# Reordering the arms of TensorE's branches in an expert loop: wide forms first, turns ascending

## The chip, the cores and the metric

One Trainium2 chip, one core of it. The metric is device time in microseconds (us) of one execution of the whole program; lower is better. Engines are named as in the profile: PE is TensorE (PEld its weight loads), DVE is VectorE, ACT is ScalarE, POOL is GpSimd, SP is SyncE, which here issues all transfers.

## What is computed

One layer of a hybrid encoder on 256 tokens of width 1024, all in float32: a combined projection, differential attention beside a Hyena convolution, an output projection, and then a mixture of experts, which takes most of the time. Its core, from the reference:

```python
logits = tok @ router_w + router_b                 # 32 experts, the top 4 of each token
g = jnp.minimum(xb @ w_gate[e] + b_gate[e], SWIGLU_LIMIT)
u = jnp.clip(xb @ w_up[e] + b_up[e], -SWIGLU_LIMIT, SWIGLU_LIMIT)
a = (u + 1.0) * (g * jax.nn.sigmoid(SWIGLU_ALPHA * g))
return a @ w_down[e] + b_down[e]                   # weighted and added to the token's sum
```

A gated embedding add and a final norm follow. Each expert has three matrices of 1024x1024, 12.6 MB together; they are read once each, and no expert without tokens is read.

## The kernel before

**Blocks.** The tokens of an expert are cut into blocks of up to 64 slots. A block is *narrow* if it is the last of its expert and has at most 32 tokens, else *wide*. The number of blocks and their kinds come from the data, so the expert part is a loop over `b` with branches on values that PE's sequencer loads from a small table: `loaded` (how far the weights must have landed), `turn_` (0, 1 or 2, below) and `narrow`. With this input there are 36 blocks: 11 wide and 25 narrow. In order (W wide, N narrow, the turn behind it) the first eighteen are W0 W0 N1 N2 W0 N0 N1 N2 N0 W1 W2 N2 N0 W1 W1 N2 N0 N1; the last six are W2 W2 W0 N1 N2 N0. They are called b0, b1, ... below.

**Weights.** An expert's weights come in six chunks `c` of 2 MB: 0 to 3 are halves of `w_gate` and `w_up`, 4 and 5 halves of `w_down`. They lie in a ring of nine places; which six an expert uses is its turn, the rank of the expert modulo 3. SP issues the transfers in order. Before the issue of a chunk it waits for the semaphore `used`, which PE raises when it has multiplied with a chunk whose place is wanted (L352 and L310 in the loops of SP), and for the last transfer with the same semaphore `d_w[c]` (L351).

**One pass of PE's loop** for block `b`, in order: `scatter` of block b-1 (L954); transposes of the selection (L1046) and, between two parts of the `gather` of block b+1 (L944), of the activations (L1054 narrow, L1059 wide); a wait for ACT's copies of the transposed tiles; the down product of block b (`down_narrow` L999, or `down` L1008); three table loads for block b+1; its biases (`open_biases_narrow` L980, or `open_biases` L964); and its gate and up products (`gate_up_narrow` L988, or `gate_up` L972). Block 0's gate and up products stand ahead of the loop, in straight code.

**The branches.** The place of a chunk in the ring must be fixed in an instruction, so each product stands in the program six times: twice (kinds) three times (turns). A copy is called an *arm*, the three of a kind a *group*. An arm that isn't wanted is passed by a taken branch (a *skip*), and a whole group by one. One product of float32 is two matmuls and two weight loads in the profile, so a down arm of 16 products is 64 instructions and a gate arm of 32 products is 128. Only PE has such arms for the products; ACT and DVE branch on the kind alone.

Of the kernel before, what the change touches and what calls it, by code (L numbers as in the profile page):

```python
# [46 lines left out]
CHUNKS = 6  # L47
# [26 lines left out]
def build(nc, a, out):  # L74
    with ExitStack() as ctx:
# [3 lines left out]
        def sem(name):  # L79
            return ctx.enter_context(nc.semaphore(name))  # L80
# [29 lines left out]
        wslot = [ring[:, c].rearrange("p (j n) -> p j n", j=4) for c in range(9)]  # L110
# [133 lines left out]
        d_w = [sem(f"d_w{c}") for c in range(CHUNKS)]  # L244
# [6 lines left out]
        s = {n: sem("s_" + n) for n in names}  # L251
# [10 lines left out]
        def slot_of(turn, c):  # L262

            return PLACES[3 * THIRDS[turn][c // 3] + c % 3]
# [351 lines left out]
        def _(pe):  # L616
# [332 lines left out]
            def scatter(done=None):  # L949

                for i in range(TI):
                    for hh in range(2):
                        r = slice(64 * hh, 64 * hh + 64)
                        m = pe.matmul(ps[2 * i + hh][:], selT[r, P * i:P * i + P], y[r, :],  # L954
                                      start=False, stop=False, skip_group_check=True)
                    if done is not None:
                        m.then_inc(done, 1)

            def open_biases():

                for bk in (4, 5):
                    for hh in range(2):
                        at = D * (bk - 4) + 512 * hh
                        pe.matmul(ps[bk][64 * hh:64 * hh + 64, :], onehot, bias3[:, at:at + 512], start=True, stop=False)  # L964

            def gate_up(c, w):

                bk = 4 + c % 2
                for j in range(4):
                    k = 4 * (c // 2) + j  # L970
                    for hh in range(2):
                        m = pe.matmul(ps[bk][64 * hh:64 * hh + 64, :], xg[:, SLOTS * k:SLOTS * k + SLOTS],  # L972
                                      w[:, j, 512 * hh:512 * hh + 512], start=False, stop=k == KD - 1)
                m.then_inc(s["used"], 1)

            def open_biases_narrow():

                for q in range(4):
                    at = 512 * q
                    pe.matmul(ps[4][NARROW * q:NARROW * q + NARROW, :], onehot[:, 0:NARROW], bias3[:, at:at + 512],  # L980
                              start=True, stop=False)
# [21 lines left out]
            def down(c, w):  # L1003

                for j in range(4):
                    at = P * j + SLOTS * (c - 4)
                    for hh in range(2):
                        m = pe.matmul(ps[7][64 * hh:64 * hh + 64, :], actT[:, at:at + SLOTS], w[:, j, 512 * hh:512 * hh + 512],  # L1008
                                      start=c == 4 and j == 0, stop=c == 5 and j == 3)
                m.then_inc(s["used"], 1)  # L1010
# [20 lines left out]
            with pe.Fori(0, NB, LAP) as lap:  # L1031
                with pe.If(lap * CHUNKS <= blocks):
                    with pe.Fori(lap, lap + LAP) as b:
                        with pe.If(b * CHUNKS <= blocks):

                            loaded = pe.value_load(table[0:1, bass.ds(b + TB, 1)], min_val=0, max_val=16 * NX)
                            turn_ = pe.value_load(table[0:1, bass.ds(b + TR, 1)], min_val=0, max_val=2)
                            narrow = pe.value_load(table[0:1, bass.ds(b + TN, 1)], min_val=0, max_val=1)
                            with pe.If(b >= 1):
                                pe.wait_ge(s["ye"], b * CHUNKS)  # L1040
                                scatter()

                            pe.wait_ge(s["sel"], b + 2)
                            pe.wait_ge(s["g"], b + 1)
                            for i in range(TI):
                                m = pe.transpose(ps[4][:, P * i:P * i + P], selw[:, i], ident)  # L1046
                            m.then_inc(s["sT"], 1)

                            gather(range(AHEAD))

                            pe.wait_ge(s["a"], b + 1)
                            with pe.If(narrow >= 1):
                                for j in range(4):
                                    m = pe.transpose(ps[5][:, SLOTS * j:SLOTS * j + SLOTS], act[0:SLOTS, j:512:4],  # L1054
                                                     ident[0:SLOTS, 0:SLOTS])
                                m.then_inc(s["aTt"], 1)
                            with pe.If(narrow <= 0):
                                for j in range(4):
                                    m = pe.transpose(ps[5][:, P * j:P * j + P], act[:, j:512:4], ident)  # L1059
                                m.then_inc(s["aTt"], 1)  # L1060

                            gather(range(AHEAD, KD))
                            pe.wait_ge(s["sTs"], b + 1)
                            pe.wait_ge(s["aTe"], b + 1)
                            with pe.If(narrow >= 1):
                                for t in (2, 1, 0):
                                    with pe.If(turn_ == t):
                                        for c in range(4, CHUNKS):
                                            pe.wait_ge(d_w[c], loaded + 16)
                                            down_narrow(c, wslot[slot_of(t, c)])  # L1070
                                pe.wait_ge(s["gxs"], b + 1)
                            with pe.If(narrow <= 0):
                                for t in (2, 1, 0):
                                    with pe.If(turn_ == t):
                                        for c in range(4, CHUNKS):
                                            pe.wait_ge(d_w[c], loaded + 16)
                                            down(c, wslot[slot_of(t, c)])
                                pe.wait_ge(s["gxs"], b + 1)
                            with pe.If(b * CHUNKS + 1 <= blocks):
                                loaded_ = pe.value_load(table[0:1, bass.ds(b + (TB + 1), 1)], min_val=0, max_val=16 * NX)  # L1080
                                turn_n = pe.value_load(table[0:1, bass.ds(b + (TR + 1), 1)], min_val=0, max_val=2)
                                narrow_n = pe.value_load(table[0:1, bass.ds(b + (TN + 1), 1)], min_val=0, max_val=1)
                                pe.wait_ge(s["gxs"], b + 2)
                                pe.wait_ge(s["onehot"], b + 2)
                                with pe.If(narrow_n >= 1):
                                    open_biases_narrow()
                                    for t in (2, 1, 0):
                                        with pe.If(turn_n == t):
                                            for c in (0, 2):
                                                pe.wait_ge(d_w[c], loaded_ + 16)  # L1090
                                                pe.wait_ge(d_w[c + 1], loaded_ + 16)
                                                gate_up_narrow(c, wslot[slot_of(t, c)], wslot[slot_of(t, c + 1)])
                                    pe.wait_ge(s["gxs"], b + 1)
                                with pe.If(narrow_n <= 0):
                                    open_biases()
                                    for t in (2, 1, 0):
                                        with pe.If(turn_n == t):
                                            for c in range(4):
                                                pe.wait_ge(d_w[c], loaded_ + 16)
                                                gate_up(c, wslot[slot_of(t, c)])  # L1100
                                    pe.wait_ge(s["gxs"], b + 1)
                            pe.wait_ge(s["gxs"], b + 1)

# [8 lines left out]
            turn_ = pe.value_load(table[0:1, TS + NE:TS + NX], min_val=0, max_val=2)  # L1112
# [508 lines left out]
```

## Time and profile before

| | us |
|---|---|
| median of 3 runs (1159.69 to 1160.98) | 1160.5 |
| the profiled execution's own time | 1161.84 |
| its span, first to last instruction | 1160.0 |
| PE busy | 957.3 (83%) |
| ACT busy | 256.4 (22%) |
| DVE busy | 248.8 (21%) |
| the 16 DMA engines busy, as a share of the span | 86.6% |

The profile is of one execution; its own time is 1.84 us more than its span. PE's busy time counts a matmul that runs at the lower clock as longer. The granted clock is given as a share of 2.4 GHz: 0.50 in a row is the level of 1.2 GHz. A stretch of the span is given by its two ends in us. In a timeline row the bracket at the end says how long the engine sat idle ahead of it and what ended that; `issue` is time in which the engine waited for nothing that the profile shows, as when its sequencer is branching, loading a value or waiting for instructions.

### The profile page before, as it was taken

Reading aid. Unit: us, or ns where it says so; the run is one execution under the profiler, and the core shown is the slowest. Engines: PE = TensorE matmul, PEld = TensorE weight load, DVE = VectorE, ACT = ScalarE, POOL = GpSimd, SP = SyncE. Lnnn points to the kernel's source line nnn. Section 1 sums busy time; section 2 is a strip of 40 time slices with the busy share of each in tenths; the row PEclk is TensorE's granted clock in tenths of the full one; section 3 lists DMA queues with packets and bytes.
Section 4 is the critical chain, followed back from the end, with each engine's and each line's share of the span. In section 5 each row is a group of like instructions: output and inputs, shape, how many; then the busy total and the mean of one; then the engine's idle time right before and its main releaser. Section 6 shows DMA issues by size and latency. Waiting matters only on the chain.

```text
span 1160.0 us, 19327 instructions
## 1 busy us (share of the span) xinstructions
PE 957.3 (83%) x6682; PEld 423.8 (37%) x6683; DVE 248.8 (21%) x575; ACT 256.4 (22%) x393; POOL 30.7 (3%) x18
## 2 busy tenths in 40 slices
PE   7999999898987788899876766687666668999686
PEld 6677644333333233343332222232222223433232
DVE  2332764112121111211121111111101101111124
ACT  3123213113123111221221111121111111222114
POOL 0050102000000000000000000000000000000000
PEclk9999999899999899999997887898878889999989
DMA  9961325199999999998999999999999999999950
GB/s 326 364 243 73 115 126 218 46 414 431 427 389 428 428 431 427 429 429 365 426 429 428 430 426 430 429 428 430 427 430 428 428 430 427 431 427 428 431 219 37
DMA packets 35371, 420.65 MB, mean 363 GB/s; under 512 B 4951, under 2 KB 6264, under 8 KB 10648
## 3 DMA queue, kind: packets, MB, share of 16 engines
q1 hardware_dynamic: 35352, 420.38, 86.6%
q8 instruction: 14, 0.23, 0.1%
q14 instruction: 5, 0.04, 0.0%
HBM read 419.31 MB, written 1.05 MB: 362 GB/s over the span
## 4 chain that ended last, share of the span: by engine, by line
DMA 48%; PE 46%; issue 3%; DVE 2%; ACT 1%; SPq 0%; DVEq 0%; ACTq 0%
DMA ring<-in_w_up 46%; PE bank L972 9%; PE bank L988 6%; PE bank L1008 5%; PE bank L657 5%; PE bank L954 3%; PE bank L999 2%; PE bank L1124 2%; PE bank L824 2%; PE bank L944 2%; PE bank L646 1%; DMA ring<-in_w_down 1%; PE bank L706 1%; PE bank L796 1%; DMA cols<-in_cols 1%
## 5 line engine op out<-in xcount | busy, mean ns | idle before, releaser
L988 PE MATMUL bank<-ring,work 128*32 128x512 f32 x1600 | 231.0, 734 | 108.1 <-DMA ring<-in_w_up 106.7
L972 PE MATMUL bank<-ring,work 128*64 128x512 f32 x704 | 159.2, 604 | 13.2 <-DMA ring<-in_w_up 5.7
L988 PEld LDWEIGHTS bank<-ring,work 128*32 128x32 f32 x1600 | 64.3, 131 | 258.4 <-issue 257.6
L1478 DVE TENSOR_SCALAR work<-bank 64x512 f32<-64x512 f32 x25 | 17.1, 683 | 454.9 <-PE bank L988 454.9
L954 PE MATMUL bank<-work 64*128 64x512 f32 x288 | 73.5, 628 | 25.3 <-issue 25.2
L999 PE MATMUL bank<-ring,work 128*32 128x512 f32 x800 | 91.0, 595 | 3.4 <-issue 3.0
L972 PEld LDWEIGHTS bank<-ring,work 128*64 128x64 f32 x704 | 50.4, 139 | 113.8 <-issue 92.3
L583 ACT ACTIVATE work<-work 64x512 f32<-64x512 f32 x25 | 15.8, 631 | 332.8 <-DVE work L1479 332.8
L1008 PE MATMUL bank<-ring,work 128*64 128x512 f32 x352 | 78.0, 595 | 7.3 <-issue 6.3
L944 PE MATMUL bank<-small,work 128*128 128x64 bf16 x1776 | 72.5, 199 | 0.8 <-DVE small L1371 0.8
L657 PE MATMUL bank<-ring 128*128 128x256 f32 x320 | 71.4, 381 | 0.0
L944 PEld LDWEIGHTS bank<-small,work 128*128 128x128 bf16 x1776 | 69.6, 118 | 3.4 <-DVE small L1371 1.6
L657 PEld LDWEIGHTS bank<-ring 128*128 128x128 f32 x320 | 60.2, 190 | 11.6 <-issue 3.8
L954 PEld LDWEIGHTS bank<-work 64*128 64x128 f32 x288 | 26.4, 189 | 74.1 <-issue 74.1
L1463 DVE TENSOR_SCALAR work<-bank 128x512 f32<-128x512 f32 x11 | 7.6, 692 | 213.4 <-PE bank L972 213.3
L591 ACT COPY work<-bank 128x512 f32<-128x512 f32 x36 | 21.1, 585 | 137.0 <-PE bank L1008 70.0
L589 ACT ACT_TABLE_LOAD x36 | 46.2, 1283 | 0.6
L1008 PEld LDWEIGHTS bank<-ring,work 128*64 128x64 f32 x352 | 25.1, 137 | 51.6 <-issue 50.3
L999 PEld LDWEIGHTS bank<-ring,work 128*32 128x32 f32 x800 | 24.0, 109 | 49.8 <-issue 49.4
L576 ACT ACTIVATE work<-work 128x512 f32<-128x512 f32 x11 | 6.9, 630 | 157.2 <-DVE work L1463 157.2
L583 ACT ACT_TABLE_LOAD x25 | 32.1, 1283 | 19.2 <-issue 19.2
L1473 DVE TENSOR_SCALAR work<-cols,rt,wb 128x128 f32<-128x128 f32 x50 | 15.1, 344 | 65.1 <-PE bank L944 65.1
(270 smaller groups left out, 707.7 us busy)
## 6 DMA issues: line engine op xcount, KB each, us to landing
ring<-in_w_gate SPq DMA_DIRECT2D x62, 2048.0 KB, 28.8
ring<-in_w_up SPq DMA_DIRECT2D x62, 2048.0 KB, 29.2
ring<-in_w_down SPq DMA_DIRECT2D x62, 2048.0 KB, 29.2
ring<-in_w_in SPq DMA_DIRECT2D x5, 2048.0 KB, 18.1
ring<-in_w_out SPq DMA_DIRECT2D x1, 4096.0 KB, 17.2
ring<-in_w_ple_gate SPq DMA_DIRECT2D x2, 2048.0 KB, 30.6
ring<-in_w_in SPq DMA_DIRECT2D x2, 1024.0 KB, 9.5
h<-in_x SPq DMA_DIRECT2D x2, 512.0 KB, 3.9
```

Of the source, the lines that this page charges most:

```text
L583: sc.activation(sg[0:SLOTS], g[0:SLOTS], ACT.Sigmoid, scale=ALPHA).then_inc(s["sg"], 1)
L589: sc.copy(xg, ps[6][:]).then_inc(s["gxs"], 1)
L591: sc.copy(y, ps[7][:]).then_inc(s["ye"], CHUNKS)
L657: m = pe.matmul(half(6 + b, c), w, aT[:, k], start=k == 0, stop=k == KD - 1)
L824: m = pe.matmul(ps[(0, 2, 6, 7)[n]][:], mixT[:, k, P * (n // 2):P * (n // 2) + P], wout[:, k, 512 * (n % 2):512 * (n % 2) + 512], start=k ...
L944: m = pe.matmul(ps[6][:, SLOTS * k:SLOTS * k + SLOTS], tok3[n][:, i, 512 * (k // 4) + k % 4:512 * (k // 4) + 512:4], sel[:, i], start=i + ...
L954: m = pe.matmul(ps[2 * i + hh][:], selT[r, P * i:P * i + P], y[r, :], start=False, stop=False, skip_group_check=True)
L972: m = pe.matmul(ps[bk][64 * hh:64 * hh + 64, :], xg[:, SLOTS * k:SLOTS * k + SLOTS], w[:, j, 512 * hh:512 * hh + 512], start=False, stop=k ...
L988: m = pe.matmul(ps[4][NARROW * q:NARROW * q + NARROW, :], xg[:, SLOTS * k:SLOTS * k + NARROW], (wg, wu)[q // 2][:, j, 512 * (q % 2):512 * ...
L999: m = pe.matmul(ps[7][NARROW * q:NARROW * q + NARROW, :], actT[:, at:at + NARROW], w[:, j, 512 * hh:512 * hh + 512], start=c == 4 and j < ...
L1008: m = pe.matmul(ps[7][64 * hh:64 * hh + 64, :], actT[:, at:at + SLOTS], w[:, j, 512 * hh:512 * hh + 512], start=c == 4 and j == 0, stop=c ...
L1124: m = pe.matmul(ps[n][:], hT[:, k, P * i:P * i + P], wpg[k // 4][:, k % 4, 512 * hh:512 * hh + 512], start=k == 0, stop=k == KD - 1)
```

## The change

In PE's loop, both places where the two kinds stand behind each other are written in the other order (wide group first, narrow group second), and each group's arms stand with turns 0, 1, 2 instead of 2, 1, 0. No instruction is added or taken away, no wait is changed, and the conditions exclude each other, so each block runs the same matmuls.

```diff
+                            with pe.If(narrow <= 0):
+                                for t in range(3):
+                                    with pe.If(turn_ == t):
+                                        for c in range(4, CHUNKS):
+                                            pe.wait_ge(d_w[c], loaded + 16)
+                                            down(c, wslot[slot_of(t, c)])
+                                pe.wait_ge(s["gxs"], b + 1)
                             with pe.If(narrow >= 1):
-                                for t in (2, 1, 0):
+                                for t in range(3):
                                     with pe.If(turn_ == t):
...
                                             down_narrow(c, wslot[slot_of(t, c)])
                                 pe.wait_ge(s["gxs"], b + 1)
-                            with pe.If(narrow <= 0):
-                                for t in (2, 1, 0):
-                                    with pe.If(turn_ == t):
-                                        for c in range(4, CHUNKS):
-                                            pe.wait_ge(d_w[c], loaded + 16)
-                                            down(c, wslot[slot_of(t, c)])
-                                pe.wait_ge(s["gxs"], b + 1)
```

The same is done with `open_biases` and `gate_up` against `open_biases_narrow` and `gate_up_narrow`, on `narrow_n` and `turn_n`.

PE's instructions at the start of the down products, the first arm of the first group (`bank` is an accumulator bank, `ring` the weights, `work` the activations; 64x512 is the wide form, 32x512 the narrow one):

```order
 L1067 COMPARE_AND_BRANCH
 L1069 REGISTER_ALU
-L999 MATMUL bank<-ring,work 32x512 x16
+L1008 MATMUL bank<-ring,work 64x512 x16
 L1067 UNCONDITIONAL_BRANCH
```

The wide arms now stand where the narrow ones stood, and the other way round; the first arm of a group was that of turn 2 and is now that of turn 0.

PE's instructions at the start of the gate and up products, right behind the three table loads, before the change:

```order
L1085 COMPARE_AND_BRANCH
L980 MATMUL bank<-bias,rt 32x512 x4
L1088 COMPARE_AND_BRANCH
L1090 REGISTER_ALU
L988 MATMUL bank<-ring,work 32x512 x32
L1088 UNCONDITIONAL_BRANCH
```

and with the change:

```order
L1085 COMPARE_AND_BRANCH
L964 MATMUL bank<-bias,rt 64x512 x4
L1088 COMPARE_AND_BRANCH
L1090 REGISTER_ALU
L972 MATMUL bank<-ring,work 64x512 x32
L1088 UNCONDITIONAL_BRANCH
```

A wide block's biases stood behind three narrow arms of 32 products, and its turn 0 arm behind two wide ones more, as the last of the loop; both now stand at the front.

PE's instructions at the end of the loop, the last arm of the last group, the loop's own branches, and the first load behind it, before the change:

```order
L1099 REGISTER_ALU
L972 MATMUL bank<-ring,work 64x512 x32
L1097 UNCONDITIONAL_BRANCH
L1094 UNCONDITIONAL_BRANCH
L1034 UNCONDITIONAL_BRANCH
L1033 ISA
L1033 COMPARE_AND_BRANCH
```

and with the change:

```order
L1098 REGISTER_ALU
L988 MATMUL bank<-ring,work 32x512 x32
L1096 UNCONDITIONAL_BRANCH
L1093 UNCONDITIONAL_BRANCH
L1034 UNCONDITIONAL_BRANCH
L1033 ISA
L1033 COMPARE_AND_BRANCH
```

A wide turn 0 block ran off the end of its arm into the loop's end; it now passes two wide arms and the whole narrow group on its way there.

## Rows read from the trace of the kernel before

**Rows 1.** The page: the span, and bytes moved in 40 equal slices of it.

```profile
span 1160.0 us, 19327 instructions
...
GB/s 326 364 243 73 115 126 218 46 414 431 427 389 428 428 431 427 429 429 365 426 429 428 430 426 430 429 428 430 427 430 428 428 430 427 431 427 428 431 219 37
```

**Rows 2.** Stretches: length, busy us of PE, PEld, DVE, ACT, POOL, clock, DMA, GB/s.

```profile
192.00:231.00 39.00, 35.59 (x198) 14.71 (x196) 6.27 (x22) 6.62 (x8) 0.00 (x0) 0.87 0.08 29
...
320.40:323.00 2.60, 2.60 (x28) 0.72 (x24) 0.00 (x0) 0.10 (x1) 0.00 (x0) 1.00 0.51 113
323.00:528.60 205.60, 175.11 (x1418) 69.77 (x1412) 34.33 (x81) 45.37 (x62) 0.00 (x0) 0.97 1.00 427
528.60:533.00 4.40, 4.40 (x24) 1.53 (x22) 0.00 (x0) 1.28 (x1) 0.00 (x0) 1.00 0.31 67
533.00:1117.00 584.00, 443.90 (x3544) 169.97 (x3542) 83.16 (x194) 112.28 (x153) 0.00 (x0) 0.90 1.00 427
```

**Rows 3.** SP's timeline: the three issues that end a pause of the transfers.

```profile
230.53 0.33 SPq L310 DMA_DIRECT2D ring<-in_w_up  x1
...
321.64 0.33 SPq L352 DMA_DIRECT2D ring<-in_w_up  x1
...
531.44 0.33 SPq L352 DMA_DIRECT2D ring<-in_w_up  x1
```

**Rows 4.** PE's timeline, 205 to 263 us: start, us, line, count, idle before.

```profile
213.53 7.09 PE L1008 MATMUL bank<-ring,work 128*64 128x512 f32 x32 [0.55 <-issue]
220.44 0.61 PE L964 MATMUL bank<-bias,rt 96*64 96x512 bf16 x4
223.92 16.87 PE L972 MATMUL bank<-ring,work 128*64 128x512 f32 x64 [2.86 <-issue]
240.71 1.99 PE L954 MATMUL bank<-work 64*128 64x512 f32 x8
...
262.29 1.99 PE L954 MATMUL bank<-work 64*128 64x512 f32 x8 [1.33 <-issue]
```

**Rows 5.** A stretch of that L972, columns as in rows 2.

```profile
223.90:229.80 5.90, 5.88 (x14) 1.73 (x16) 0.00 (x0) 0.00 (x0) 0.00 (x0) 0.50 0.02 6
```

**Rows 6.** Instruction packets in 217:217.5, 220.5:221, 224.1:224.6, 227.5:228, 231:1120: packets, MB, share.

```profile
q8 instruction: 1, 0.02, 16.6%
q8 instruction: 1, 0.02, 16.8%
q8 instruction: 1, 0.02, 11.5%
q8 instruction: 1, 0.02, 12.8%
q14 instruction: 1, 0.01, 0.0%
```

**Rows 7.** Straight code between two packets of queue q8, columns as in rows 2.

```profile
119.20:161.30 42.10, 41.21 (x128) 23.13 (x127) 32.29 (x46) 11.41 (x24) 3.52 (x3) 1.00 0.42 165
```

**Rows 8.** PE's timeline in later passes, columns as in rows 4.

```profile
253.92 7.04 PE L988 MATMUL bank<-ring,work 128*32 128x512 f32 x64
...
290.11 0.62 PE L964 MATMUL bank<-bias,rt 96*64 96x512 bf16 x4 [1.35 <-issue]
290.88 13.95 PE L972 MATMUL bank<-ring,work 128*64 128x512 f32 x64
...
310.72 7.09 PE L1008 MATMUL bank<-ring,work 128*64 128x512 f32 x32 [0.93 <-issue]
...
331.10 3.64 PE L999 MATMUL bank<-ring,work 128*32 128x512 f32 x32 [0.32 <-issue]
335.30 0.40 PE L980 MATMUL bank<-bias,rt 96*32 96x512 bf16 x4 [0.55 <-issue]
...
375.06 0.40 PE L980 MATMUL bank<-bias,rt 96*32 96x512 bf16 x4 [1.12 <-issue]
...
456.68 7.09 PE L1008 MATMUL bank<-ring,work 128*64 128x512 f32 x32 [0.40 <-issue]
...
472.57 1.99 PE L954 MATMUL bank<-work 64*128 64x512 f32 x8 [1.60 <-issue]
```

**Rows 9.** PE's timeline, the last block's second half of gate and up.

```profile
1097.55 4.94 PE L988 MATMUL bank<-ring,work 128*32 128x512 f32 x32 [6.14 <-DMA ring<-in_w_up]
```

More of the change, by code:

```diff
@@ L1084, in _ @@
                                 pe.wait_ge(s["onehot"], b + 2)
+                                with pe.If(narrow_n <= 0):
+                                    open_biases()
+                                    for t in range(3):
+                                        with pe.If(turn_n == t):
+                                            for c in range(4):
+                                                pe.wait_ge(d_w[c], loaded_ + 16)
+                                                gate_up(c, wslot[slot_of(t, c)])
+                                    pe.wait_ge(s["gxs"], b + 1)
                                 with pe.If(narrow_n >= 1):
                                     open_biases_narrow()
-                                    for t in (2, 1, 0):
+                                    for t in range(3):
                                         with pe.If(turn_n == t):
@@ L1092, in _ @@
                                                 gate_up_narrow(c, wslot[slot_of(t, c)], wslot[slot_of(t, c + 1)])
[L1093 to L1100, printed above, removed]
                                     pe.wait_ge(s["gxs"], b + 1)
```

## The prediction

> **What bounds the kernel now.** I read the page first: once the experts run, the transfers move 427 to 431 GB/s in nearly every slice [rows 1]. At that rate nothing that PE saves is seen, because the transfers set the pace. So I looked next for the places where they pause, in a table of stretches. There are three. From 192 to 231 us they move 29 GB/s, from 320.4 to 323 us 113, and from 528.6 to 533 us 67; between and behind these it is 427 [rows 2]. At each pause SP has no place to load into until PE has used one; the issues that end the pauses stand at 230.53, 321.64 and 531.44 us [rows 3]. The last is followed by 584 us at full rate, at whose end PE itself waits 6.14 us for a chunk [rows 9]. The chain is therefore: PE until 321.64 (the transfers between only follow it, and run dry again), transfers until PE begins to wait for them and on, PE's lead gone again by 531.44, transfers to 1097.55, and PE to the end. Time that PE saves before 321.64 counts in full, as long as it saves no more behind the first pause than the second pause is long; what it saves between about 448 (when it last waits for a chunk) and 531.44 counts up to the length of the third; in the long stretch it counts for nothing.
>
> I then read PE's timeline at the first pause. Behind the down product of b0 and the biases there is an idle 2.86 us ended by nothing but issue, and the L972 behind it takes 16.87 us [rows 4], where the same 64 matmuls take 13.95 later [rows 8]. For its first 5.9 us the granted clock was 0.50, the level of 1.2 GHz [rows 5]; PE had been idle just before. What is late is in the packet counts of the instruction queue: packets of queue q8 lie in the half microseconds at 217, 220.5, 224.1 and 227.5, and then none until 1120 us; the only packet there is q14's [rows 6]. In straight code 128 matmuls and 127 weight loads lie between two such packets [rows 7], so I take a packet, a *page*, for some 256 instructions of PE. This is then the first pass of the loop: pages come in sequence, one per (227.5-217)/3, or 3.5 us, when the sequencer wants to pass over them. From b0's down arm to the arm of L972 turn 0, before the change, lie all narrow gate arms (3x128) and two wide ones (256): 640 instructions, two and a half pages. Once the loop has been walked it stays on the chip.
>
> **The change, part by part.** *Start (a).* b0 and b1 are wide and of turn 0. Wide arms of turn 0 now come first in both groups. The down arm needs no skip (0.55 us idle before it now [rows 4]), and from its end to the gate arm there are five down arms of 64 and the control instructions between, some 370, instead of some 700; the one page that this can wait for is covered by the 7.09 us of L1008. The 2.86 us idle goes, and with it, I take it, the low clock behind it: 16.87-13.95 = 2.92. Together 0.55+2.86+2.92 = 6.3 us gained.
>
> *The stall comes back (b).* Behind this L972 the sequencer must now pass two wide arms and the narrow group: 2x128+3x128 = 640 instructions again, three page ends, before it can return to the loop's top. What covers it is the rest of L972. A narrow gate arm has as many instructions, takes 7.04 us and is followed by 1.33 us of idle: 7.04+1.33-0.27 = 8.1 us from its start to the next L954 is the sequencer's own need [rows 4, 8]. L972 lasts 13.95, so 5.85 us are free. Of three steps of 3.45 us the first is fetched while the arm is issued; two, 6.9 us, remain: a gap of 6.9-5.85 plus a quarter for the skips, 1.3 us. Bounds: nothing, and all three exposed, 10.35-5.85 = 4.5 us; where the gap is above the 2.86 that went with a low clock, 2.9 us more. I take 1.3, as the arm has half a page in which its successor can arrive.
>
> *Skips in later passes (c).* The price of a skip: the idle behind a narrow down arm is 0.55 us at turn 0 (no arm to pass) and 1.12 at turn 2 (two), and ahead of a wide one 0.93 at turn 0 (group and two arms) and 0.40 at turn 2 (group only) [rows 8]: 0.27 us each. Over a whole pass the number of skips hardly changes; what changes is where they stand. Ahead of a wide down arm they are exposed; behind it 7.09 us of matmuls hide them. Ahead of a wide block's biases they are exposed too, if a narrow block is before it (1.35 us at 290.11 [rows 8]). Behind a narrow gate arm of turn 2 two arms and the group are passed now and none afterwards: 1.60 [rows 8] less 3x0.27. Narrow down arms get the opposite: one to three skips ahead, of which the first is hidden (0.32 for two at turn 0 [rows 8]).
> From b1 to 321.64: two wide down arms of turn 0 lose three skips each, -1.62; the gate arm of b2 (turn 1) one, -0.28; b3 (narrow, turn 2, a wide one next): +0.59 ahead, -1.07 behind, -0.15 between biases and arm; b2's own cancel. Sum -2.5 us. Its part behind the restart of the transfers is under the second pause's 2.6 us.
> From 448 to 531.44: the exit of b10's gate arm -0.27, its down arm (wide, turn 2) +0.27, the exit of b11's gate arm -0.82, b11 -0.13, b12 -0.27, the wide down arm of b13 (turn 1) -0.27. Sum -1.5 us, under the third pause's 4.4.
> At the end b35 (narrow, turn 0) passes two arms where it passed one group, twice, and saves one ahead: +0.3.
> Bounds of this part: nothing, if a skip over fewer instructions costs less and the new ones more, and -5 if all of the skips behind turn 2 are saved in full.
>
> *Sum.* -6.3+1.3-2.5-1.5+0.3 = -8.7 us. The profiled execution had 1161.84, so 1153.1 by its own time; it is 1.3 above the median, and against that 1160.5-8.7 = **1151.8 us**.
>
> **Two rules weighed.** The rows show a packet for each page that is passed, not for the target alone. The Trainium skill (Runtime: NRT & Kernel Launch, Instruction fetch mechanics) says that a taken branch out of the window forces a fetch of the target page before execution goes on. By that alone term (b) would be one step, under the 5.85 us that are free, and the sum -10.0; four packets in a row speak for steps. A skip costs 0.27 us in the rows. The Trainium skill (Advanced Engine Details and Errata, Control Flow Timing) gives about 51 ns for a branch and 108 ns for a compare and branch. An estimate from that page makes (c) some -1.5 instead of -3.7 and the sum -6.5; I go by the rows.
>
> **The rivals.**
> *The stall only moves.* All three pages are exposed behind b1 and PE falls to the low clock there: (b) is 4.5+2.9 = 7.4, the sum -2.6, 1157.9 us. For it: the fetch seems to start only when the sequencer crosses a page's end. Against: half of the arm is left to run when its last instruction is issued.
> *Slower.* The sequencer is held by a full queue of PE until L972 is nearly done, so none of the 13.95 us covers the three pages: 10.35+2.9-6.3 = +7.0, and with (c) +3.3: 1163.8 us. It decides from a stall of 7.1 us behind b1 on. Against it: L954 followed the same L972 without idle before [rows 4], with all the table loads between.
> *Nothing.* The transfers hide it all, 1160.5. For it: 427 GB/s over 790 us [rows 2]. Against: the pauses, which end exactly at PE's releases [rows 3].
>
> **How the numbers follow.** The forecast 0.70 (own range 1149.5 to 1154.5: from a gap of nothing to half of the skips lost), the moved stall 0.14, nothing 0.07, slower 0.09. The range 1149.5 to 1158 takes in the first two. About 0.2%, 2.3 us, is what a measurement of this kernel can tell from no change. Faster by more than that: the first two, 0.84; within it 0.07; slower 0.09.
>
> **What would show it.** In the changed profile: L972 of b1 starts at 220.5 to 221 us with no idle and takes 13.95; the first pause ends near 224.3; the idle before the L954 behind it is near 1.3, and q8 packets end by about 232 us; L1008 of b1 and b4 follow with some 0.1 us idle; the second pause is half as long, its end near 314; PE again waits at the end for the last chunk. I am wrong if that L954 still starts at 240, or if it finds a low clock behind the gap.

## The result, and the profile after

| | before | changed |
|---|---|---|
| median of 20 runs, us | 1160.53 (1157.9 to 1161.2) | 1161.91 (1160.27 to 1165.47) |
| the profiled execution's own time | 1161.84 | 1160.27 |
| its span | 1160.0 | 1158.5 |

The ratio is 1.0018, interval [1.0012, 1.0025]. The medians are 1.4 us apart and the means 2.1 us (1162.2 against 1160.1), which is the 0.18% of the ratio: slower, by just under the 0.2% that the prediction set as its bound, where 1151.8 us was forecast and the range ended at 1158. The profiled execution is the fastest of the 20, so its span misleads if it is set against the span of before; a second profile of the same kernel, 1164.03 us, stands under the experiments.

The page of the changed kernel, its span and its bytes in 40 slices:

```profile
span 1158.5 us, 19327 instructions
...
GB/s 347 393 194 73 104 137 218 102 327 431 429 414 430 428 429 429 427 428 388 429 429 428 428 429 429 428 429 429 427 429 429 427 429 429 427 429 430 427 217 37
```

The slices 8 to 10 (counted from 1) now read 102, 327, 431 where they read 46, 414, 431 [rows 1]: the transfers start sooner and then pause a second time. SP's timeline, the three issues of [rows 3] and, as the second, the one that ends the new pause:

```profile
225.64 0.33 SPq L310 DMA_DIRECT2D ring<-in_w_up  x1
...
252.20 0.34 SPq L352 DMA_DIRECT2D ring<-in_w_up  x1
...
321.67 0.33 SPq L352 DMA_DIRECT2D ring<-in_w_up  x1
...
529.86 0.33 SPq L352 DMA_DIRECT2D ring<-in_w_up  x1
```

The first pause ends 4.9 us sooner than in [rows 3], the one near 321 us at the same time, the last 1.6 us sooner. The same stretches as in [rows 2], with the new pause ahead of them:

```profile
246.00:253.00 7.00, 6.88 (x76) 3.96 (x76) 0.93 (x4) 2.83 (x4) 0.00 (x0) 1.00 0.18 77
320.40:323.00 2.60, 2.60 (x28) 0.72 (x24) 0.00 (x0) 0.14 (x1) 0.00 (x0) 1.00 1.06 384
528.60:533.00 4.40, 4.40 (x22) 1.49 (x20) 0.00 (x0) 0.00 (x0) 0.00 (x0) 1.00 0.58 168
```

The pause near 321 us is nearly gone (384 GB/s, where [rows 2] have 113), but the issue behind it comes no sooner.

PE's timeline in the first pass, against [rows 4]:

```profile
212.66 7.09 PE L1008 MATMUL bank<-ring,work 128*64 128x512 f32 x32
221.55 0.62 PE L964 MATMUL bank<-bias,rt 96*64 96x512 bf16 x4 [1.80 <-issue]
222.00 13.91 PE L972 MATMUL bank<-ring,work 128*64 128x512 f32 x64
242.47 3.39 PE L954 MATMUL bank<-work 64*128 64x512 f32 x8 [6.56 <-issue]
...
248.51 7.09 PE L1008 MATMUL bank<-ring,work 128*64 128x512 f32 x32
```

The idle ahead of L972 is gone and it runs at the full clock, 13.91 us. Behind it PE now stands idle for 6.56 us, and L954 takes 3.39 instead of 1.99. Instruction packets of queue q8 in 216:216.5, 219:219.5, 234.5:235.5, 235.5:236.5 and 242:243 us:

```profile
q8 instruction: 1, 0.02, 11.8%
q8 instruction: 1, 0.02, 11.7%
q8 instruction: 1, 0.02, 6.0%
q8 instruction: 1, 0.02, 9.8%
q8 instruction: 1, 0.02, 6.4%
```

```profile
L1088 PEldq COMPARE_BRANCH  x2: 223/276/328, 231.5 to 231.9; - x2
L1093 PEldq COMPARE_BRANCH  x1: 6667/6667/6667, 232.4 to 232.4; - x1
L1034 PEldq COMPARE_BRANCH  x2: 80/128/176, 239.1 to 239.8; - x2
```

The sequencer leaves the arm at 231.5 us, 9.5 us after its start and 4.4 us before its last matmul ends. Passing the two other wide arms takes 0.9 us. Then the branch that passes the narrow group, L1093 at 232.4, is held for 6.67 us, where a branch that isn't held takes some 0.2. From 239.1 to L954 at 242.47 it walks the loop's top with its three table loads, 3.4 us. So 4.4-0.9-3.4 = 0.1 us of L972 was free to cover the fetch, and the idle is the held branch. In the kernel before it left the same arm just as late, at 236.3 with L972 ending at 240.8, but nothing held it:

```profile
L1094 PEldq COMPARE_BRANCH  x1: 174/174/174, 236.3 to 236.3; - x1
```

In later passes the skips moved as written:

```profile
282.13 1.99 PE L954 MATMUL bank<-work 64*128 64x512 f32 x8 [0.76 <-issue]
...
287.41 3.64 PE L999 MATMUL bank<-ring,work 128*32 128x512 f32 x32 [0.58 <-issue]
291.31 0.62 PE L964 MATMUL bank<-bias,rt 96*64 96x512 bf16 x4 [0.27 <-issue]
...
310.75 7.09 PE L1008 MATMUL bank<-ring,work 128*64 128x512 f32 x32
```

The idle ahead of b3's L954 is 0.76, ahead of its down arm 0.58, ahead of b4's biases 0.27 where [rows 8] have 1.35, and ahead of b4's down arm nothing where they have 0.93.

### The profile page after: what moved, and what is told of

It is laid out like the page before. It is cut to its first block, busy times and chain, and to the rows that moved or that the text cites. A ratio compares the mean times of both kernels' runs of the same rounds, so it can differ in the third digit from the quotient of the medians.

```text
span 1158.5 us, 19327 instructions
## 1 busy us (share of the span) xinstructions
PE 956.2 (83%) x6682; PEld 424.5 (37%) x6683; DVE 248.9 (21%) x575; ACT 256.4 (22%) x393; POOL 30.7 (3%) x18
## 4 chain that ended last, share of the span: by engine, by line
PE 47%; DMA 46%; issue 3%; DVE 2%; ACT 1%; SPq 0%; DVEq 0%; ACTq 0%
DMA ring<-in_w_up 46%; PE bank L972 9%; PE bank L988 6%; PE bank L657 6%; PE bank L1008 6%; PE bank L954 3%; PE bank L999 3%; PE bank L944 2%; PE bank L1124 2%; PE bank L824 2%; PE bank L646 1%; PE bank L706 1%; PE bank L796 1%; PE bank L1046 1%; PE bank L1059 1%
## 5 line engine op out<-in xcount | busy, mean ns | idle before, releaser
L988 PE MATMUL bank<-ring,work 128*32 128x512 f32 x1600 | 231.1, 734 | 108.7 <-DMA ring<-in_w_up 106.8
L972 PE MATMUL bank<-ring,work 128*64 128x512 f32 x704 | 156.1, 595 | 10.9 <-DMA ring<-in_w_up 5.9
L988 PEld LDWEIGHTS bank<-ring,work 128*32 128x32 f32 x1600 | 65.5, 131 | 257.8 <-issue 257.7
L954 PE MATMUL bank<-work 64*128 64x512 f32 x288 | 74.7, 638 | 27.0 <-issue 26.8
L972 PEld LDWEIGHTS bank<-ring,work 128*64 128x64 f32 x704 | 50.0, 137 | 108.5 <-issue 86.1
L1008 PE MATMUL bank<-ring,work 128*64 128x512 f32 x352 | 78.0, 595 | 4.1 <-issue 3.6
L954 PEld LDWEIGHTS bank<-work 64*128 64x128 f32 x288 | 26.4, 193 | 76.7 <-issue 76.7
L1008 PEld LDWEIGHTS bank<-ring,work 128*64 128x64 f32 x352 | 25.1, 137 | 48.4 <-issue 48.1
```

What stands on the lines that cost most here:

```text
L988: m = pe.matmul(ps[4][NARROW * q:NARROW * q + NARROW, :], xg[:, SLOTS * k:SLOTS * k + NARROW], (wg, wu)[q // 2][:, j, 512 * (q % 2):512 * ...
```

## The experiments

Two theories were put against each other for the 6.56 us; neither starts from the sequencer's rows above. Q: the sequencer is held by PE's queue and leaves the gate arm only as it ends, so no part of the fetch is covered. C: its packets wait behind the weight transfers, which run by then. All ratios are to the kernel before.

**The changed kernel again.** No edit.

> The changed kernel once more, beside the next three, for a second profile of it. Two theories of the 6.56 us of idle behind b1's gate arm (the prediction had 1.3). Theory Q (queue): the sequencer is held back by PE's full queue until the arm is nearly done and only then passes the page ends, so nothing of the fetch is covered. Theory C (contention): the pages are asked for in time, but their packets wait behind the weight transfers, which run by then. Both expect the idle again at 5 to 8 us; under C it should scatter from run to run by some us, as it depends on where the transfers stand, under Q it should repeat within 0.5 us. Time against before: 1.000 to 1.003.

1162.48 us (1161.44 to 1165.76), 1.0025 [1.0015, 1.0036]. Its profile, of an execution of 1164.03 us:

```profile
223.47 0.62 PE L964 MATMUL bank<-bias,rt 96*64 96x512 bf16 x4 [1.91 <-issue]
223.92 15.61 PE L972 MATMUL bank<-ring,work 128*64 128x512 f32 x64
246.13 3.79 PE L954 MATMUL bank<-work 64*128 64x512 f32 x8 [6.61 <-issue]
```

The long idle repeats within 0.05 us, and so does the held branch (L1093, 6.72 us at 236.0). What differs is L972: 15.61 us instead of 13.91, behind nearly the same idle ahead of the biases (1.91 and 1.80), and all of it 1.9 us later, 1.8 of which were there at the L1008 before. Of these, 1.1 us are the low clock ahead of L1008: from L936 to L1008 this execution takes 7.47 us and the first profile 6.34, with a granted clock of 0.82 against 1.00. The kernel before took 7.52 without its idle, partly at 0.50 as well. The first profile had a full clock there that isn't the change's doing. The issues that end the pauses of [rows 3] are here:

```profile
229.26 0.33 SPq L310 DMA_DIRECT2D ring<-in_w_up  x1
326.30 0.33 SPq L352 DMA_DIRECT2D ring<-in_w_up  x1
534.54 0.33 SPq L352 DMA_DIRECT2D ring<-in_w_up  x1
```

They are 1.3 us sooner, 4.7 later and 3.1 later than before. So part of the gain at the start is not had in every execution, which fits the wide scatter and a median above the first profile. That the low clock is what makes the difference of the medians was seen in two profiles only.

**Gate and up arms alone in the new order.**

```diff
-  with pe.If(narrow_n >= 1): ... t in (2, 1, 0)   with pe.If(narrow_n <= 0): ... t in (2, 1, 0)
+  with pe.If(narrow_n <= 0): ... t in range(3)    with pe.If(narrow_n >= 1): ... t in range(3)
```

> Only the gate and up products are in the new order, the down products as before. The long exit behind b1's L972 (two wide arms and the narrow group of gate arms) is the same, so both theories expect the idle of 5 to 8 us there. The sequencer passes the first page end of the loop ahead of the down arm again (packet near 213.4 us), so the 1.8 us idle ahead of L964 goes and L972 starts near 220.6. It loses the gain at wide down arms of turn 0 (0.8 us each, two before the second pause). Expected against before: within 0.2% of it, 1159 to 1162 us.

1162.00 us, 1.0015 [1.0006, 1.0024]. L972 starts at 220.91 with no idle ahead of the biases and takes 13.91 us; the idle ahead of L954 is 6.63, the held branch 6.64. As expected by both: the harm is all in the gate arms' order, and the 1.80 us ahead of the biases come from the down arms'.

**Down arms alone in the new order.**

```diff
-  with pe.If(narrow >= 1): ... t in (2, 1, 0)   with pe.If(narrow <= 0): ... t in (2, 1, 0)
+  with pe.If(narrow <= 0): ... t in range(3)    with pe.If(narrow >= 1): ... t in range(3)
```

> Only the down products are in the new order, the gate arms as before. The first page end of the loop is passed behind the down arm of b0 and not ahead of it, packet near 216.3 instead of 213.4 us, and three pages follow in steps of 3.45: L972 of b0 starts near 226.5 instead of 223.9, with the low clock behind it, about 2.6 us later, and there is no stall behind it (both theories). Wide down arms of turn 0 gain 0.8 us each. Expected: +2.6-1.6 before the second pause, -0.5 before the third, so 1159.5 to 1162 us.

1161.51 us, 1.0011 [1.0002, 1.002]. PE's timeline:

```profile
221.97 0.76 PE L964 MATMUL bank<-bias,rt 96*64 96x512 bf16 x4 [2.31 <-issue]
225.37 15.81 PE L972 MATMUL bank<-ring,work 128*64 128x512 f32 x64 [2.64 <-issue]
241.11 1.99 PE L954 MATMUL bank<-work 64*128 64x512 f32 x8
```

Two idles ahead of L972, none behind: the sequencer is held twice, 2.41 us at L1072 and 2.82 at L1097. A group that starts with the wanted arm puts off the first page end (its packet comes at 216.3 us instead of 213.5), and with it every later page.

**Turns ascending, groups as before.** In all four loops:

```diff
-  for t in (2, 1, 0):
+  for t in range(3):
```

> Narrow group first as before, but the turns ascend in both groups. b0's gate arm is then the first wide one: one page step instead of two behind L964, which L1008 covers, so L972 starts near 221 us at the full clock (5.8 us gained). Its exit passes two wide arms and one page end. Theory Q: that page is one step, 3.45 us, exposed but for some tenths: idle of 2 to 3.5 us ahead of L954, net gain of 2.5 to 4 us. Theory C: the packet comes late by as much as it did in the changed kernel for the first of its pages, idle of 0 to 6 us. Expected 1155 to 1159 us; if the idle is above 5.8 the gain is gone.

**1154.02 us** (1153.01 to 1155.55), 0.9948 [0.9936, 0.9961].

```profile
220.04 0.62 PE L964 MATMUL bank<-bias,rt 96*64 96x512 bf16 x4
220.49 13.91 PE L972 MATMUL bank<-ring,work 128*64 128x512 f32 x64
234.33 1.99 PE L954 MATMUL bank<-work 64*128 64x512 f32 x8
```

No idle ahead and none behind, better than either theory expected. The stretch in which the changed kernel has its new pause:

```profile
245.00:254.00 9.00, 9.00 (x78) 2.39 (x74) 0.00 (x0) 1.87 (x2) 0.00 (x0) 1.00 1.00 426
```

The arm of turn 0 stands in the middle of the six here: L1008 covers the pages ahead of it, and the packet of one of the pages behind it comes at 224.3 us, early in the arm. When the sequencer leaves the arm at 230.0 us, no branch behind it takes more than 0.33 us. L954 stands 6.4 us sooner than in [rows 4], about as much as the median gains (6.2 us).

**The changed kernel with the weights held back.**

```diff
+            sp.wait_ge(s["sT"], 2)
             for c in range(3, CHUNKS):
                 sp.wait_ge(s["used"], before + (c - 2))
```

> The changed kernel, with SP held ahead of its first load into a used place until PE has begun b1's pass, so that no weights move while PE's instructions are fetched behind b1's gate arm. Theory C (the packets wait behind weight transfers): the last needed packet comes 2 to 3 us sooner, and the idle ahead of L954 falls from 6.6 to about 4 us. Theory Q (only the sequencer's lateness): packets and idle stay where they are, 6.3 to 6.9 us. Both expect the whole run slower, by the 8 to 12 us that the transfers start later.

1174.11 us, one run, slower as expected; the transfers move 2 GB/s between 224 and 240 us. PE's timeline (all lines one further down), and the packets in 236:236.7 and 236.9:237.5 us:

```profile
224.04 15.43 PE L973 MATMUL bank<-ring,work 128*64 128x512 f32 x64
243.95 3.61 PE L955 MATMUL bank<-work 64*128 64x512 f32 x8 [4.47 <-issue]
```

```profile
q8 instruction: 1, 0.02, 9.9%
q8 instruction: 1, 0.02, 20.9%
```

The branch that passes the narrow group:

```profile
L1094 PEldq COMPARE_BRANCH  x1: 4481/4481/4481, 236.0 to 236.0; - x1
```

The held branch falls from 6.67 us to 4.48 and the idle from 6.6 to 4.47: theory C is worth 2.1 us. The rest stays. The packets now start 0.5 and 1.0 us behind the branch's start, where they started 2.6 and 3.7 us behind it beside the weights. As before, the sequencer leaves the arm 4.4 us ahead of its end and uses these up without the fetch. So Q is right in what it is worth, 4.5 us with nothing of the fetch covered, and wrong in saying that the arm is left only as it ends.

**The kernel before with traffic in its pause.**

```diff
+            for n in range(8):
+                if n >= 2:
+                    sp.wait_ge(d_dum[n % 2], 16 * (n // 2))
+                sp.dma_start(out[0, P * (n % 2):P * (n % 2) + P], a["w_gate"][0, 31, 128 * n:128 * n + 128]).then_inc(d_dum[n % 2], 16)
+            ...
```

> The kernel before, with eight copies of half a megabyte each, two in flight, added in the pause of the transfers from about 210 us on, so that the fetch of its first pass goes beside traffic. Theory C: the steps between instruction packets grow beyond 3.45 us, to 4.5 or more, and the idle ahead of L972 (2.86 us) grows by 2 to 5 us, the run with it. Theory Q: steps and idle as before. Two transfers in flight are less traffic than 16 engines busy with weights, so a rise of 1 us or more counts for C.

1166.76 us, one run. PE's timeline (L1015 is the down arm, L971 the biases, L979 the gate arm):

```profile
213.73 4.93 PE L1015 MATMUL bank<-ring,work 128*64 128x512 f32 x21 [1.15 <-issue]
219.50 2.79 PE L1015 MATMUL bank<-ring,work 128*64 128x512 f32 x11 [0.84 <-issue]
225.84 1.06 PE L971 MATMUL bank<-bias,rt 96*64 96x512 bf16 x4 [3.55 <-issue]
229.32 16.79 PE L979 MATMUL bank<-ring,work 128*64 128x512 f32 x64 [2.42 <-issue]
```

Now the down arm itself is torn in two and the biases wait 3.55 us; the gate arm starts 5.4 us later than in [rows 4]. Packets start at 217.1, 223.3, 226.4 and 231.2 us, where the kernel before has them at 213.5, 217.2, 220.6 and 224.4. The first comes 3.6 us later, with 264 GB/s between 209 and 217 us, and all others follow it. This speaks for C, but only in part: the two branches that are held behind the down arm take 3.08 us (174 GB/s beside it) and 2.90 us (209 GB/s), not more than the 3.26 us of the one before the change. (The copies go to the output, which the kernel writes afterwards.)

**Groups swapped, turns descending.**

```diff
-  with pe.If(narrow_n >= 1): ...   with pe.If(narrow_n <= 0): ...
+  with pe.If(narrow_n <= 0): ...   with pe.If(narrow_n >= 1): ...
```

and the same for the down arms, `t in (2, 1, 0)` kept.

> Wide group first as in the change, but turns descend as before. b0's gate arm is then the third wide one and the narrow group lies behind it. If the stall depends only on which pages lie ahead of and behind that arm: one page step is needed on the way in (target one page further than what L1008 covers, idle of 0 to 3 us ahead of L972) and the exit passes the narrow group, one or two page ends, at least one not yet asked for: idle of 3 to 7 us ahead of L954. Expected 1159 to 1163 us, clearly slower than with turns alone (1154.0).

1167.81 us in the median, 1.006 [1.0043, 1.0077], but in two groups: three of twelve runs from 1159.65 to 1160.70, nine from 1165.64 to 1170.92. The profile is of 1159.65, with 5.55 us of idle ahead of L954 and L1093 held for 6.24.

**The same again,** with no edit, for a profile of the other group.

> The order with kinds swapped and turns descending once more, for a profile: its twelve times fell in two groups, near 1160 and near 1168 us, and the first profile was of the faster one. If the profiled execution is near 1168, the 8 us are in one place: an instruction packet of the first pass that comes 6 to 9 us later, ahead of L954 behind b1's gate arm, where the faster one has 5.55 us of idle. If they are spread over the loop, the fetch is not what makes the two groups.

1168.26 us. The row of instruction packets in this profile's page, and the timeline:

```profile
q8 instruction: 17, 0.28, 0.1%
...
240.00 3.78 PE L954 MATMUL bank<-work 64*128 64x512 f32 x8 [5.12 <-issue]
...
254.74 0.40 PE L980 MATMUL bank<-bias,rt 96*32 96x512 bf16 x4
260.08 10.02 PE L988 MATMUL bank<-ring,work 128*32 128x512 f32 x64 [4.94 <-DMA ring<-in_w_up]
```

The branches of L1096, ahead of that L988, and the clock in it (columns as in rows 2):

```profile
L1096 PEldq COMPARE_BRANCH  x2: 68/2832/5596, 254.1 to 259.8; - x2
...
260.10:266.00 5.90, 5.90 (x28) 1.52 (x32) 0.00 (x0) 0.00 (x0) 0.00 (x0) 0.50 0.49 208
```

The packets of the 1159.65 us execution, from its page:

```profile
q8 instruction: 14, 0.23, 0.1%
```

My expectation named the wrong place. The idle ahead of L954 is no longer; three packets more come later, at 257.3, 263.0 and 272.0 us, and the narrow arm of b2 waits 4.94 us for the first and then runs 10.02 us instead of 7.04, its first 5.9 at the low clock. The row gives a weight transfer as the releaser, since it landed at about that time; but the branch ahead of the arm was held for 5.60 us, until after the packet at 257.3. The two make the 8 us. As the same program brought 14 packets in the other execution, three pages that had been on the chip must have been brought again; which ones, the trace doesn't say. Why that happens in some executions and not in others stays open.

**Turns ascending in the gate arms alone.** Only the two lower loops are edited as above.

> Only the turns of the gate and up arms ascend; groups and down products as before. If the gain of the run with all turns ascending is the place of b0's gate arm in the stream of pages, it is all here: L972 near 220.5 us at full clock, no idle behind it, 1153.5 to 1155.5 us. If the down arms carried part of it (their two skips fewer at turn 0 are worth 0.5 us at each of b0, b1 and b4), it is 0.5 to 1.5 us slower than that run.

1154.85 us, 0.996 [0.9947, 0.9973]: nearly all of the gain is there. The 0.8 us that remain can't be told from nothing: the two intervals overlap.

**Down arms as in the change, gate arms with turns ascending.**

> Gate and up arms as in the fastest run so far (narrow group first, turns ascending), the down arms as in the change (wide first, ascending). If an early crossing of the loop's first page end matters, this one loses: b0's down arm comes ahead of that page end, the packet falls from 214 to 216.3 us, the biases wait 1.8 us more and L972 starts near 222 instead of 220.5. The wide down arms of turn 0 gain 0.3 to 0.5 us each against that run. Expected 1154 to 1156.5 us, 0 to 2 us slower than with all turns ascending and narrow groups first (1154.0).

1155.58 us, 0.9958 [0.9945, 0.9972]. In its profile the biases wait 2.50 us and L972, at 223.23, takes 15.48; there is no idle behind it. The change's down order shows no harm and no use here.

**Work in the idle, 28 small matmuls.**

```diff
                                 with pe.If(narrow_n <= 0):
+                                    with pe.If(b <= 0):
+                                        for _ in range(28):
+                                            pe.matmul(ps[5][0:64, :], onehot, bias3[:, 0:512], start=True, stop=True)
                                     open_biases()
```

> The kernel before, with 28 small matmuls (bfloat16, 64x512, into a bank that is free then) written ahead of the biases of block b1, in pass 0 alone, so that PE has 2.5 to 3 us of work in the 2.86 us in which it waited. If the low clock behind that idle costs what I read (L972 16.87 instead of 13.9 us), the clock stays up and L972 ends up to 2.9 us sooner, unless the 57 more instructions move a page end: 1157.5 to 1160 us. If the low clock comes from something else, L972 still takes 15.5 to 17 us and the time is as before or up to 1 us more.

1163.93 us, 1.0026 [1.0016, 1.0036]. That is above the 1160 expected: the small matmuls took 0.21 us each, 5.8 in all, twice what I had counted. (A first form of this run, with the block's own biases written seven times more, gave no result, and so shows nothing.) L972 behind them:

```profile
229.66 13.95 PE L972 MATMUL bank<-ring,work 128*64 128x512 f32 x64 [0.57 <-issue]
```

Full clock, but started too late. **And 13 of them:** `range(13)`.

> The same with 13 small matmuls instead of 28: they took 0.21 us each, so these take 2.7 us, as long as the idle they stand in. The 28 kept the clock up (L972 in 13.95 us) but ended 5.8 us after L1008. Expected now: L972 starts near 224, takes 13.9 to 14.5 us instead of 16.9, the first pause ends 2.5 to 3 us sooner, 1157 to 1158.5 us. If the idle merely moves behind the small matmuls and the clock falls all the same, the time is that of before.

1159.04 us, 0.9994 [0.9985, 1.0003].

```profile
224.01 14.27 PE L972 MATMUL bank<-ring,work 128*64 128x512 f32 x64 [0.26 <-issue]
238.21 1.99 PE L954 MATMUL bank<-work 64*128 64x512 f32 x8
```

Same start as in [rows 4], 2.6 us shorter, L954 2.5 us sooner, with a granted clock of 1.00 from 224.1 to 238.2 us. In this profile the low clock's cost is as it was read from the trace, and it goes with the idle. Of the 2.5 us the medians show 1.25, less than was expected, and the interval takes in no change, so what it is worth in a typical execution stays uncertain.

**The fastest order again.**

> The fastest order (narrow group first, turns ascending) once more, on whichever chip comes, for a second profile. Expected: 0.994 to 0.996 of before, L972 of b0's pass in 13.9 us, no idle ahead of the L954 behind it, 14 instruction packets in all and none between 240 and 1100 us.

1154.70 us, 0.9952 [0.9938, 0.9965]; L972 in 13.91 us, L954 behind it without idle, 14 packets. It repeats.

## Why the prediction was wrong

*What bounds the kernel* held. The issue at 321.67 us stands 3.7 us behind the start of PE's L988 (317.99), as the one at 321.64 did before (317.96). The first pause ends 4.9 us sooner than in [rows 3]; that nothing of it is left at 321.67 is PE's own loss, the stall under (b).

*Start (a)* was right in kind. The idle ahead of L972 went and with it the low clock, 16.87 to 13.91 us. It was too large by 1.4 us in the first profile: 1.80 us of idle appear ahead of the biases, because the down arm is now passed before the first page end, whose packet falls from 213.5 to 216.3 us. I had called that page covered by L1008; the sequencer was held for it for 2.45 us, at L1072. And 4.9 is the lucky figure: it has 1.2 us of full clock ahead of L1008 in it. In the second profile the clock falls behind the idle all the same (15.61 us), and the whole start gains 1.3 us.

*The stall that comes back (b)* is the step that failed: 1.3 us predicted, 6.56 measured, and 1.40 more for L954 at the low clock, together 8.0. The upper bound of 4.5 failed too. The wrong term is the cover: I took what the sequencer needs for a narrow arm, 8.1 us, for a wide one too, and counted the remaining 5.85 us of L972 as free. Measured, 0.1 us is free. The sequencer leaves the narrow L988 of b2 4.3 us after its start (258.2) and the wide L972 9.5 us after its start (231.5): PE then has some 26 and some 20 of the 64 matmuls left. So in both arms the sequencer stays a like number of matmuls ahead and goes at PE's pace, and PE takes twice as long over a wide arm. What is left of the arm then goes to the skips and the loop's top.

The price of the fetch, two steps or 6.9 us, looks right against the held branch's 6.67, and is so by luck. Two packets came, but 1.1 us apart and not 3.45; with the weights held back they cost 4.48 us. The other 2.2 us are the weight transfers that run by then, which I had left out: the step of 3.45 us was read in the pause of the transfers. The rows had shown this, as the packets of [rows 6] lie just where [rows 2] have 29 GB/s; I looked for the number and not for what was beside it. Both signs that I had named for being wrong came: L954 does not start before 240 us, and it finds the low clock behind the gap.

The rule of the Trainium skill that I weighed (Runtime: NRT & Kernel Launch, Instruction fetch mechanics: a taken branch out of the window forces a fetch of the target page) came nearer to the case of groups swapped than I allowed: three pages were brought again there. For the changed kernel neither it nor my steps gave the price: both packets came within 1.1 us, and the branch was held for 2.6 us ahead of the first and 1.4 us behind the landing of the second.

*Skips (c)* came near. From the end of L954 in b1's pass, 3.16 us late against before, to the release at 321.67, 0.03 late, the changed kernel gains 3.1 us (2.5 predicted); to 529.86 1.6 more (1.5 predicted); at the end it loses 0.36 (span 1.5 us shorter, last chunk's L988 1.86 sooner, at 1095.69), 0.3 predicted. The second profile has 2.6 and 1.6 for the first two.

*The rivals.* The moved stall came, at 8.0 instead of 7.4 us (its 4.5 and 2.9 were 6.56 and 1.40). The slower rival had named why nothing was covered, PE's pace in the arm, though it took the sequencer to leave the arm later than it does. With the numbers of the first profile the sum is -4.9+8.0-3.1 = 0 at 321.67 and -1.6+0.36 behind it: -1.2 us, near its -1.5. The median is 1.4 us above before instead. The second profile, whose span is 2.2 us longer than before, has 1.7 us of low clock in L972, 1.1 more ahead of L1008, 0.4 more in L954, and a start 0.7 us later; what brings the clock down in one execution and not in another stays open. I had given the two rivals 0.23 between them.

## What to carry to other kernels

In a loop with branches the first pass is another program than the rest: it waits for its own instructions, and an arm's place decides whether that wait falls beside long work or ahead of something that others wait for. Here the gate arm of the first pass did best with what must be passed half ahead of it and half behind: turning the arms' order alone gave 0.4 to 0.5%. Before counting a long arm as cover, read when the sequencer leaves it: it left a wide arm 9.5 us and a narrow one 4.3 us after the start. A cost read in a quiet stretch isn't the cost in a busy one (4.48 against 6.67 us): look at what the DMA engines do beside the row before moving it.

## What the runs showed of the hardware

- A branch of PE's sequencer that waited for one packet was held for 2.4 to 3.4 us with the transfers at 5 to 7 GB/s (nine in eight profiles, as L1072 in the changed kernel and L1097 before), and for 5.6 to 6.2 us beside 426 to 433 GB/s of weights (three, with groups swapped). Two packets within 1.1 us held one for 4.48 us quiet and 6.64 to 6.72 beside the weights.
- In all sixteen of these holds and in the two beside the copies (3.08 and 2.90 us), the branch ended 1.4 to 1.5 us after the last packet had landed.
- PE's sequencer left a wide gate arm (changed kernel, 231.5 us) with some 20 of its 64 matmuls left to run, and a narrow one (before, 258.2 us) with some 26.
- The same program brought 14 pages in one execution and 17 in another: three were fetched again in the next pass, and that execution was 8.6 us longer.
- An idle of 1.8 to 1.9 us was followed by L972 at the full clock in one execution (13.91 us) and partly at the lower one in another (15.61, with 0.52 granted from 224 to 227.5 us); an idle of 0.3 to 0.6 was followed by 13.95 and 14.27.
